# State-space scan on one core: the y products of two heads issued in one burst over both halves of the array's columns

## The chip, the cores and the metric

The kernel runs on one core of one Trainium2 chip. The metric is the device time of one execution in microseconds. The kernel before takes 3646.69 us, the median of three runs (3644.69 to 3654.62).

A core has five engines that run on their own and wait for each other by semaphores: PE (matrix products), DVE (element-wise vector work), ACT (activation functions), POOL (more element-wise work) and SP (which here only issues DMAs). PE reads its operands from the on-chip memory SBUF and writes to the accumulator memory PSUM, which has eight banks of 512 fp32 columns over 128 partitions.

## What is computed

The program is a chain of two model halves with state-space, attention, delta-rule and feed-forward layers on a sequence of 528 tokens (16 of them meta tokens). The change is in the first layer, the state-space mixer. Of the reference, cut to what matters:

```python
a_cs = jnp.cumsum(jnp.transpose(dt_c * a.reshape(G, E), (0, 3, 4, 1, 2)), axis=-1)
decay_in = jnp.exp(jnp.where(causal, a_cs[..., :, None] - a_cs[..., None, :], -jnp.inf))
cb = jnp.einsum('bclgn,bcsgn->bgcls', c_c, b_c)
y_diag = jnp.einsum('bgcls,bgecls,bcsgep->bclgep', cb, decay_in, xdt)
...
y = (y_diag + y_off).reshape(b, nc * Q, SSM_D_INNER)[:, pf:pf + L]
y = y + (xs.reshape(b, L, SSM_HEADS, P).astype(f32) * d_skip.astype(f32)[:, None]).reshape(b, L, SSM_D_INNER)
hg = (y * jax.nn.silu(z.astype(f32))).reshape(b, L, G, SSM_D_INNER // G)
hg = hg * lax.rsqrt(jnp.mean(hg * hg, axis=-1, keepdims=True) + NORM_EPS)
```

There are 32 heads in 4 groups of 8; each head has 64 channels. The kernel doesn't cut the sequence into chunks: for each head it builds the whole causal matrix of weights (cb times decay, source token by target token) and multiplies it with the head's 64 channels of x. That is the y product.

## The kernel before, in words

The causal matrix is kept packed: five blocks of source tokens (128, 128, 128, 128 and 16 rows), each with only the target columns from its first token on, 1,360 columns in all. The buffer `dec` holds three such matrices; head hh uses buffer hh % 3. Two heads form a pair p = hh // 2 and share one 128-partition tile of the result: the even head's y lies in PSUM partitions 0 to 63, the odd head's in 64 to 127, in two banks (4 and 5 for even p, 2 and 3 for odd p). A y product has 64 stationary columns, so it uses one half of the array's columns, and which half follows from the partitions that it writes.

Per head hh the steps are these. All waits are on semaphores that count finished steps.

- PE, `bcast` (line 634, 4 instructions): spreads the head's cumulative log decay over the partitions, into banks 6 and 7 for even heads and 0 and 1 for odd ones. It waits until the exponentials of head hh - 2 are done.
- DVE, `log_decay` (line 827, 5 instructions): subtracts, clamps at zero and writes the log decay into `dec[hh % 3]`. It waits for the broadcast, and, since the buffer is that of head hh - 3, for y product hh - 3 (`ssd_y` at least hh - 2).
- ACT, `decay` (lines 730, 733, 734): the exponentials, partly from PSUM, partly in place.
- DVE, `weights` (lines 836 and 837): multiplies with the causal C-B product of the group. Its end releases `ssd_m`.
- PE, `y_product` (line 669, 7 products, each two instructions since the operands are fp32): waits for `ssd_m` at least hh + 1, and releases `ssd_y`.

Per pair, DVE's `take_y` (lines 845 and 851) adds the skip term and multiplies with the gate, and POOL squares the result (lines 911 to 917). Once per group: PE's `cb_products` (line 644, waits for y taken up to pair 4g - 2) and `x_transposes` (line 654, waits until DVE's `take_cb` has read the C-B product), DVE's `take_cb` (803, 806) and `take_x` (814, waits for all y products of the group before), PE's `group_sum` (line 679, waits for POOL's squares and for a taken y), ACT's `group_factor` (742, 745), and four times DVE's `group_full` (856) and `group_lo` (862) with ACT's `group_hi` (750) between.

Each engine runs its own hand-written order. PE, for head hh: broadcast of head hh + 2 (or, at a group's last head, the next group's C-B products), the group sum if hh is the fourth head of a group, y product hh, then at a group's last head the transposes and the broadcast. DVE, for head hh: log part of hh + 2, weighting of hh + 1 (at a group's last head: take C-B, weighting of hh + 1, take x, log part of hh + 2), and for even hh taking y of pair hh / 2 - 1, then at heads 4 to 7 of a group a `group_full` and, from head 5 on, a `group_lo` of the group before. ACT: exponentials of hh + 2, then the group's work. Behind the stage comes the output projection (`gemm`, line 265).

Of the kernel before, what the change touches and what calls it, by code (L numbers as in the profile page):

```python
# [39 lines left out]
HPG = SSM_HEADS // GROUPS  # L40
# [70 lines left out]
def build_program(nc, slabs, params, x_in, rel_in, consts_in, out):  # L111
    ctx = ExitStack()
    with ctx:
        sems = {}

        def S(name):
            if name not in sems:
                sems[name] = ctx.enter_context(nc.semaphore(name))
            return sems[name]
# [60 lines left out]
        ps = ctx.enter_context(nc.psum_tensor("ps", [P, 8, 512], F32))  # L180
# [24 lines left out]
        def halves(T):  # L205
            return ((0, 264), (264, 264)) if T == LA else ((0, SEQ),)
# [319 lines left out]
        def tiles_out(name):  # L526

            return 2 + TILE0[name] + TILES[name]
# [58 lines left out]
        dec = take("decay", 3, LPK)  # L587
        cbm = take("cb", LPK)
        x_tok = take("x_tok", 5, 512)
# [17 lines left out]
        def packed(i, t):  # L607

            return LOFF[i] + t - LBLK[i][0]

        def ssd_pe(pe):
            gemm(pe, "dt", xh, xl, LA, ready=(S("x_lo"), 0), norm=0)
            for name in ("bc", "xs", "z"):
                gemm(pe, name, xh, xl, LA)
            pe.wait_ge(S("tile_taken"), tiles_out("z"))
            pe.wait_ge(S("conv_used"), 2 + 24)

            pe.wait_ge(S("ssd_scan"), 1)
            for i, (s0, n, _) in enumerate(LBLK):
                pe.transpose(ps[0:n, 6, 32 * i:32 * i + 32], dt_rows[R32, s0:s0 + n], ident[R32, R32])  # L620
            for i, (s0, n, _) in enumerate(LBLK):
                mm = pe.transpose(ps[0:n, 7, 32 * i:32 * i + 32], a_rows[R32, s0:s0 + n], ident[R32, R32])
            mm.then_inc(S("ssd_rows_t"), 1)

            def bcast(hh):

                if hh == 0:
                    pe.wait_ge(S("ssd_tok"), 1)
                if hh >= 2:
                    pe.wait_ge(S("ssd_exp"), hh - 1)  # L630
                if hh % HPG == 1:
                    pe.wait_ge(S("ssd_xt_taken"), 5 * (hh // HPG) + 5)
                for bk, l0, n in HALF:
                    mm = pe.matmul(ps[:, 6 * (1 - hh % 2) + bk, 0:n], ident[R32, hh:hh + 1].to_broadcast((SSM_HEADS, P)),
                                   a_rows[R32, l0:l0 + n], start=True, stop=True)
                mm.then_inc(S("ssd_bc"), 1)

            def cb_products(g):
                if g:
                    pe.wait_ge(S("ssd_exp"), HPG * g)  # L640
                    pe.wait_ge(S("ssd_y_taken"), 4 * g - 1)
                for i, (s0, n, _) in enumerate(LBLK):
                    for bk, c, t, m in LBANK[i]:
                        mm = pe.matmul(ps[0:n, CB_BANK[bk], c:c + m], bc_t[:, g, s0:s0 + n], bc_t[:, GROUPS + g, t:t + m],
                                       start=True, stop=True)
                mm.then_inc(S("ssd_cb"), 1)

            def x_transposes(g):
                pe.wait_ge(S("ssd_cb_taken"), g + 1)
                for i, (s0, n, _) in enumerate(LBLK):  # L650
                    if i == 4:
                        pe.wait_ge(S("ssd_xt_taken"), 5 * g + 1)
                    for f in range(4):
                        mm = pe.transpose(ps[0:n, CB_BANK[i % 4], P * f:P * f + P], X[:, 4 * g + f, s0:s0 + n], ident[:])
                    mm.then_inc(S("ssd_xt"), 1)

            def y_product(hh):
                p, po, e = hh // 2, 64 * (hh % 2), hh % HPG
                yb = 4 if p % 2 == 0 else 2
                if hh % 2 == 0 and p >= 2:  # L660
                    pe.wait_ge(S("ssd_y_taken"), p - 1)
                if e == 4 and hh > HPG:
                    pe.wait_ge(S("ssd_gln"), hh // HPG)
                if e == 0:
                    pe.wait_ge(S("ssd_xt_taken"), 5 * (hh // HPG) + 5)
                pe.wait_ge(S("ssd_m"), hh + 1)
                for i, (s0, n, _) in enumerate(LBLK):
                    for bk, c, t, m in PIECES[i]:
                        mm = pe.matmul(ps[po:po + 64, yb + bk, c:c + m], x_tok[0:n, i, 64 * e:64 * e + 64],
                                       dec[0:n, hh % 3, packed(i, t):packed(i, t) + m], start=i == 0,  # L670
                                       stop=(bk, i) in ((0, 1), (1, 4)), skip_group_check=True)
                mm.then_inc(S("ssd_y"), 1)

            def group_sum(g):
                pe.wait_ge(S("ssd_gsq"), 7 * (g + 1))

                pe.wait_ge(S("ssd_y_taken"), 4 * g + 5 if g + 1 < GROUPS else 15)
                for k, (c, m) in enumerate(halves(LA)):
                    mm = pe.matmul(ps[:, 4 + k, 0:m], ones[:, 0:P], gsq[g % 2][:, c:c + m], start=True, stop=True)
                mm.then_inc(S("ssd_gsum"), 1)  # L680


            bcast(0)
            cb_products(0)
            x_transposes(0)
            bcast(1)
            for hh in range(SSM_HEADS):
                g, e = hh // HPG, hh % HPG
                last_of_group = e == HPG - 1 and g + 1 < GROUPS
                if last_of_group:  # L690
                    cb_products(g + 1)
                elif hh + 2 < SSM_HEADS:
                    bcast(hh + 2)
                if e == 3 and g:
                    group_sum(g - 1)
                y_product(hh)
                if last_of_group:
                    x_transposes(g + 1)
                    bcast(hh + 2)
            group_sum(GROUPS - 1)  # L700
            pe.wait_ge(S("ssd_exp"), SSM_HEADS)
            pe.wait_ge(S("ssd_gln"), GROUPS)
            pe.wait_ge(S("ssd_y_taken"), 16)
            gemm(pe, "ssd_out", hg_hi, hg_lo, LA, ready=(S("hg_lo"), 0))
# [995 lines left out]
        def finish_dve(dve):  # L1700
            stats_dve(dve, 9, SEQ)
            for kt in range(KT):
# [6 lines left out]
        mlp0 = mlp_parts(0, 6, 6, 7, (7, "dn_norm_2", 0))  # L1709
        mlp1 = mlp_parts(1, 8, 8, 9, None)  # L1710
        parts = [(ssd_pe, ssd_dve, ssd_act, ssd_pool), ffn0, (sb_pe, sb_dve, sb_act, sb_pool), ffn1,
                 (nothing, join_dve, join_act, nothing), (rel_pe, rel_dve, rel_act, rel_pool), mlp0,
                 (dn_pe, dn_dve, dn_act, dn_pool), mlp1, (nothing, finish_dve, lambda e: stats_act(e, 9, SEQ), nothing)]
# [159 lines left out]
```

## Time and profile before

| | |
|---|---|
| median of the runs | 3646.69 us |
| span of the profiled execution | 3649.7 us |
| PE busy (products) | 3307.7 us, 91% |
| DVE busy | 1953.0 us, 54% |
| ACT busy | 1090.0 us, 30% |
| POOL busy | 395.7 us, 11% |
| first broadcast of the scan starts at | 303.50 us |
| first y product starts at | 319.03 us |
| last take_y starts at | 494.49 us |
| output projection starts at | 502.44 us |

The profile is of one execution; its span is the time from the first to the last instruction, and no time outside it is shown. Busy times of PE contain the depth of its pipeline, so a product that starts every 0.23 us can be shown with 0.39 us: spacing is read from starts. Weight loads are a row of their own (PEld) and overlap the products. The chain of waits that ended last is put to PE for 57% of the span, most of that to the projections of line 265 (42%); in the scan stage it shows no more than the last group sum, so that stage is read from the order of time.

### The profile page before, as it was taken

The numbers are of one execution on the slowest core, as the hardware profiler recorded it, in microseconds if no ns is written. First come the engines' busy times: TensorE is split into PE (matmuls) and PEld (weight loads), VectorE is DVE, ScalarE is ACT, GpSimd is POOL, SyncE is SP. The second block draws the span as 40 slices with busy tenths as digits, with TensorE's granted clock in tenths as the row PEclk, the third lists the DMA queues.
The fourth block names the chain that finished last, engine by engine and source line by source line (L and its number), as shares of the span: only waits on it lengthen the run. The fifth ranks groups of instructions, "written<-read, shape, count | busy, mean of one in ns | idle before, by whom it ended". The sixth has DMA issues, their size and how long they took to land.

```text
span 3649.7 us, 49964 instructions
## 1 busy us (share of the span) xinstructions
PE 3307.7 (91%) x19456; PEld 2815.8 (77%) x19456; DVE 1953.0 (54%) x2842; ACT 1090.0 (30%) x1693; POOL 395.7 (11%) x446
## 2 busy tenths in 40 slices
PE   6997889899998888989997988899999988799998
PEld 6995579899998555889995844688876677778886
DVE  5746864655743222575565344544466666664444
ACT  3223442322222554232222123222223433222221
POOL 2000221000100111200004000200020122220002
PEclk9998989999998777999998989999999998899999
DMA  3220012232332000223332310233332200013332
GB/s 114 81 87 18 1 36 86 75 92 87 92 92 64 1 1 1 64 75 92 86 87 64 97 35 24 64 92 98 92 92 81 74 14 1 1 54 91 95 95 81
DMA packets 64335, 235.00 MB, mean 64 GB/s; under 512 B 7248, under 2 KB 7248, under 8 KB 63952
## 3 DMA queue, kind: packets, MB, share of 16 engines
q1 hardware_dynamic: 62928, 229.05, 21.1%
q0 software_dynamic: 1280, 4.20, 0.5%
q8 instruction: 88, 1.44, 0.2%
q14 instruction: 39, 0.32, 0.0%
HBM read 231.12 MB, written 2.10 MB: 64 GB/s over the span
## 4 chain that ended last, share of the span: by engine, by line
PE 57%; DVE 14%; ACT 7%; issue 6%; POOL 1%; DVEq 1%; ACTq 0%; POOLq 0%
PE ps L265 42%; DVE conv_acc L307 5%; ACT w_high L227 3%; PE ps L961 2%; PE ps L968 2%; PE ps L1161 1%; PE ps L1159 1%; DVE conv_acc L304 1%; PE ps L950 1%; PE ps L1181 1%; PE ps L1407 1%; PE ps L1402 1%; DVE t L419 1%; DVE rvar L376 1%; PE ps L1410 1%
## 5 line engine op out<-in xcount | busy, mean ns | idle before, releaser
L265 PE MATMUL ps<-x_hi,w_high 128*128 128x264 f32 (+1 forms) x3416 | 896.1, 320 | 97.6 <-DVE x_lo L318 45.7
L265 PE MATMUL ps<-x_lo,w_high 128*128 128x264 f32 (+1 forms) x3416 | 886.1, 318 | 0.0
L265 PE MATMUL ps<-x_hi,w_low 128*128 128x264 f32 (+1 forms) x3416 | 884.5, 317 | 0.0
L232 DVE TENSOR_TENSOR w_low<-w_raw,w_high 128x1024 fp32r<-128x1024 f32 x426 | 560.2, 1315 | 272.6 <-ACT w_high L227 271.5
L265 PEld LDWEIGHTS ps<-x_hi,w_high 128*128 128x128 f32 x3416 | 566.2, 189 | 167.5 <-issue 75.1
L227 ACT ACTIVATE w_high<-w_raw 128x1024 fp32r<-128x1024 f32 x426 | 445.8, 1050 | 590.1 <-DMA w_raw<-in_slabs 579.0
L265 PEld LDWEIGHTS ps<-x_lo,w_high 128*128 128x128 f32 x3416 | 564.6, 189 | 43.5 <-issue 1.9
L265 PEld LDWEIGHTS ps<-x_hi,w_low 128*128 128x128 f32 x3416 | 564.9, 189 | 42.4
L265 PE MATMUL ps<-mid_hi,w_high 128*128 128x264 f32 (+1 forms) x1472 | 425.2, 335 | 26.9 <-DVE mid_lo L404 20.6
L265 PE MATMUL ps<-mid_lo,w_high 128*128 128x264 f32 (+1 forms) x1472 | 425.8, 336 | 0.0
L265 PE MATMUL ps<-mid_hi,w_low 128*128 128x264 f32 (+1 forms) x1472 | 424.2, 335 | 0.0
L329 DVE TENSOR_TENSOR h<-ps,h 128x512 f32<-128x512 f32 (+1 forms) x144 | 100.5, 698 | 420.6 <-PE ps L265 420.6
L265 PEld LDWEIGHTS ps<-mid_hi,w_high 128*128 128x128 f32 x1472 | 253.1, 191 | 59.5 <-DVE mid_lo L404 21.9
L265 PEld LDWEIGHTS ps<-mid_lo,w_high 128*128 128x128 f32 x1472 | 252.5, 191 | 27.9
L265 PEld LDWEIGHTS ps<-mid_hi,w_low 128*128 128x128 f32 x1472 | 252.7, 191 | 27.2
L307 DVE SCALAR_TENSOR_TENSOR conv_acc<-conv_in,par,conv_acc 128x528 f32<-128x528 f32 (+1 forms) x320 | 246.5, 770 | 46.7 <-DVE conv_acc L304 3.8
L356 POOL TENSOR_TENSOR sqa<-h 128x528 f32<-128x528 f32 (+1 forms) x10 | 12.8, 1279 | 1512.2 <-DVE h L329 1476.1
L961 PE MATMUL ps<-sb_softplus,consts 16*16 16x16 f32 (+2 forms) x192 | 83.9, 534 | 54.4 <-POOL sb_softplus L1105 54.4
L360 POOL TENSOR_TENSOR sqb<-h 128x528 f32<-128x528 f32 (+1 forms) x70 | 105.1, 1502 | 193.8 <-DVE h L329 191.8
L294 DVE TENSOR_TENSOR conv_in<-ps,rstd 128x528 f32<-128x528 f32 (+1 forms) x136 | 95.3, 701 | 55.6 <-PE ps L265 53.5
L496 ACT ACTIVATE mid_hi<-t 128x512 f32 x64 | 40.6, 634 | 263.7 <-DVE t L476 263.7
L314 ACT ACTIVATE x_hi<-h,par 128x528 fp32r<-128x528 f32 (+1 forms) x72 | 51.0, 728 | 228.4 <-DVE h L329 215.7
(315 smaller groups left out, 3657.3 us busy)
## 6 DMA issues: line engine op xcount, KB each, us to landing
w_raw<-in_slabs SPq DMA_DIRECT2D x426, 512.0 KB, 3.6
rel_bias<-in_rel POOLq DMA_DIRECT2D x16, 256.0 KB, 3.6
h<-in_x SPq DMA_DIRECT2D x1, 2112.0 KB, 8.9
out_y<-h SPq DMA_DIRECT2D x8, 256.0 KB, 2.1
consts<-in_consts SPq DMA_DIRECT2D x1, 1032.0 KB, 13.3
par<-in_params SPq DMA_DIRECT2D x1, 346.5 KB, 9.3
```

Of the source, the lines that this page charges most:

```text
L227: act.activation(w_high[:, n % RING, :], w_raw[:, n % RING, :], ACT.Copy).then_inc(S("w_hi"), 1)
L232: dve.tensor_tensor(w_low[:, n % RING, :], w_raw[:, n % RING, :], w_high[:, n % RING, :].bitcast(F32), ALU.subtract).then_inc(S("w_lo"), 1)
L265: mm = pe.matmul(ps[:, 2 * tslot + k, 0:n], w, a[:, kb, c:c + n], start=first, stop=fin)
L294: op = dve.tensor_tensor(cut(dst, T), src, cut(rstd[:, 0:T], T), ALU.mult)
L304: dve.tensor_scalar(acc, src[:, off:off + T], wcol(0), None, ALU.mult).then_inc(S("conv"), 1)
L307: dve.scalar_tensor_tensor(acc, src[:, off + k:off + k + T], wcol(k), acc, ALU.mult, ALU.add).then_inc(S("conv"), 1)
L314: act.activation(xh[:, kt, 0:T], hv(kt, T), ACT.Copy, scale=col(gain, gk + kt)).then_inc(S("x_hi"), 1)
L329: dve.tensor_tensor(cut(hv(u, T), T), ps_tile((TILE0[name] + u) % 2, T), cut(hv(u, T), T), ALU.add).then_inc(S("tile_taken"), 1)
L360: pool.tensor_tensor(sqb[:, 0:T], hv(kt, T), hv(kt, T), ALU.mult).then_inc(S("sumsq"), 1)
L496: act.activation(mh[:, bass.ds(j + 4 * i, 1), 0:SEQ].rearrange("p a t -> p (a t)"), t1[:, j % 2, 0:SEQ], ACT.Square).then_inc(S("mid_hi"), 1)
L961: mm = pe.matmul(ps[0:n, b0 + bk, c:c + m], neg_tri[0:n, 0:n], sp_t[0:n, hh % 2, packed(i, t):packed(i, t) + m], start=False, stop=True, s ...
L968: mm = pe.matmul(ps[0:n, b0 + bk, c + a - t:c + m], neg_ones[0:nj, 0:n], sp_t[0:nj, hh % 2, packed(j, a):packed(j, a) + t + m - a], start= ...
```

## The change

`y_product(hh)` becomes `y_products(p)`, called at the odd head of a pair. For each piece it issues the even head's product and then the odd head's, so that successive products lie in opposite halves of the array's columns. It waits for the weights of both heads (`ssd_m` at least 2p + 2), and releases `ssd_y` by 2 at its end. Nothing changes on the other engines, in the buffers or in the other waits. The whole diff:

```diff
--- before.py
+++ after.py
@@ -654,22 +654,24 @@
                         mm = pe.transpose(ps[0:n, CB_BANK[i % 4], P * f:P * f + P], X[:, 4 * g + f, s0:s0 + n], ident[:])
                     mm.then_inc(S("ssd_xt"), 1)
 
-            def y_product(hh):
-                p, po, e = hh // 2, 64 * (hh % 2), hh % HPG
-                yb = 4 if p % 2 == 0 else 2
-                if hh % 2 == 0 and p >= 2:
+            def y_products(p):
+
+                yb, e = 4 if p % 2 == 0 else 2, 2 * p % HPG
+                if p >= 2:
                     pe.wait_ge(S("ssd_y_taken"), p - 1)
-                if e == 4 and hh > HPG:
-                    pe.wait_ge(S("ssd_gln"), hh // HPG)
+                if e == 4 and 2 * p > HPG:
+                    pe.wait_ge(S("ssd_gln"), 2 * p // HPG)
                 if e == 0:
-                    pe.wait_ge(S("ssd_xt_taken"), 5 * (hh // HPG) + 5)
-                pe.wait_ge(S("ssd_m"), hh + 1)
+                    pe.wait_ge(S("ssd_xt_taken"), 5 * (2 * p // HPG) + 5)
+                pe.wait_ge(S("ssd_m"), 2 * p + 2)
                 for i, (s0, n, _) in enumerate(LBLK):
                     for bk, c, t, m in PIECES[i]:
-                        mm = pe.matmul(ps[po:po + 64, yb + bk, c:c + m], x_tok[0:n, i, 64 * e:64 * e + 64],
-                                       dec[0:n, hh % 3, packed(i, t):packed(i, t) + m], start=i == 0,
-                                       stop=(bk, i) in ((0, 1), (1, 4)), skip_group_check=True)
-                mm.then_inc(S("ssd_y"), 1)
+                        for z in range(2):
+                            mm = pe.matmul(ps[64 * z:64 * z + 64, yb + bk, c:c + m],
+                                           x_tok[0:n, i, 64 * (e + z):64 * (e + z) + 64],
+                                           dec[0:n, (2 * p + z) % 3, packed(i, t):packed(i, t) + m], start=i == 0,
+                                           stop=(bk, i) in ((0, 1), (1, 4)), skip_group_check=True)
+                mm.then_inc(S("ssd_y"), 2)
 
             def group_sum(g):
                 pe.wait_ge(S("ssd_gsq"), 7 * (g + 1))
@@ -693,7 +695,8 @@
                     bcast(hh + 2)
                 if e == 3 and g:
                     group_sum(g - 1)
-                y_product(hh)
+                if hh % 2:
+                    y_products(hh // 2)
                 if last_of_group:
                     x_transposes(g + 1)
                     bcast(hh + 2)
```

## Rows read from the trace of the kernel before

**Rows 1.** Busy time by engine over the scan stage (us, then instructions), last granted clock, DMA.

```profile
303.40:501.30 197.90, 164.97 (x720) 106.03 (x720) 165.04 (x358) 85.32 (x250) 40.45 (x28) 0.88 0.00 1
```

**Rows 2.** Waits in the same stage: total us, times, longest us.

```profile
DVE ssd_decay L827 <- PE ps L634: 17.7, 13, 2.0
...
PE ps L669 <- DVE ssd_decay L837: 9.4, 8, 1.9
```

**Rows 3.** Order of time in group 0 (start us, us, engine, line): heads 1 and 2.

```profile
324.43 2.70 PE L669 MATMUL ps<-ssd_decay,ssd_x_tok 128*64 128x256 f32 x14
...
327.06 1.15 PE L634 MATMUL ps<-sqb,consts 32*128 32x256 f32 x4
...
328.25 1.42 DVE L827 TENSOR_SCALAR ssd_decay<-ps,ssd_a_tok 128x128 f32<-128x128 f32 x5 [0.74 <-PE ps L634]
329.60 1.53 DVE L836 TENSOR_TENSOR ssd_decay<-ssd_decay,ssd_cb 128x1344 f32<-128x1344 f32 x1
...
331.15 0.87 DVE L845 SCALAR_TENSOR_TENSOR mix_x<-mix_x,par,ps 128x256 f32<-128x256 f32 x2
331.54 0.20 ACT L734 ACTIVATE ssd_decay<-ssd_decay 16x16 f32<-16x16 f32 x1
```

**Rows 4.** Order of time: last weighting instruction of heads 1, 7, 9, 15, 17, 23, 25, 31.

```profile
323.25 0.16 DVE L837 TENSOR_TENSOR ssd_decay<-ssd_decay,ssd_cb 16x16 f32<-16x16 f32 x1
...
346.90 0.16 DVE L837 TENSOR_TENSOR ssd_decay<-ssd_decay,ssd_cb 16x16 f32<-16x16 f32 x1
...
363.86 0.15 DVE L837 TENSOR_TENSOR ssd_decay<-ssd_decay,ssd_cb 16x16 f32<-16x16 f32 x1
...
392.88 0.15 DVE L837 TENSOR_TENSOR ssd_decay<-ssd_decay,ssd_cb 16x16 f32<-16x16 f32 x1
...
411.98 0.15 DVE L837 TENSOR_TENSOR ssd_decay<-ssd_decay,ssd_cb 16x16 f32<-16x16 f32 x1
...
441.52 0.15 DVE L837 TENSOR_TENSOR ssd_decay<-ssd_decay,ssd_cb 16x16 f32<-16x16 f32 x1
...
460.43 0.16 DVE L837 TENSOR_TENSOR ssd_decay<-ssd_decay,ssd_cb 16x16 f32<-16x16 f32 x1
...
488.36 0.15 DVE L837 TENSOR_TENSOR ssd_decay<-ssd_decay,ssd_cb 16x16 f32<-16x16 f32 x1
```

**Rows 5.** Order of time on PE at the end of group 0.

```profile
350.58 2.70 PE L669 MATMUL ps<-ssd_decay,ssd_x_tok 128*64 128x256 f32 x14
...
353.20 2.61 PE L654 MATMUL ps<-consts,mix_x 128*128 128x128 f32 x20
```

**Rows 6.** Order of time: four places with y products after different PE waits.

```profile
344.30 2.67 PE L669 MATMUL ps<-ssd_decay,ssd_x_tok 128*64 128x256 f32 x14 [1.06 <-DVE ssd_decay L837]
...
407.31 4.31 PE L669 MATMUL ps<-ssd_decay,ssd_x_tok 128*64 128x256 f32 x14
...
418.23 4.35 PE L669 MATMUL ps<-ssd_decay,ssd_x_tok 128*64 128x256 f32 x14 [1.83 <-DVE ssd_decay L837]
...
485.81 6.88 PE L669 MATMUL ps<-ssd_decay,ssd_x_tok 128*64 128x256 f32 x28 [1.94 <-DVE ssd_decay L837]
```

**Rows 7.** Order of time: the group sum, and one scaling and split of the group before.

```profile
374.96 1.16 PE L679 MATMUL ps<-conv_acc,consts 128*128 128x264 f32 x4
...
388.78 0.75 DVE L856 SCALAR_TENSOR_TENSOR mix_x<-mix_x,par,rstd 128x528 f32<-128x528 f32 x1
...
389.46 0.69 DVE L862 TENSOR_TENSOR hg_lo<-mix_x,hg_hi 128x528 fp32r<-128x528 f32 x1
```

**Rows 8.** Weighting on DVE: group of the stage (busy us, mean ns), then ns min/median/max.

```profile
L836 DVE TENSOR_TENSOR ssd_decay<-ssd_decay,ssd_cb 128x1344 f32<-128x1344 f32 x32 | 53.8, 1683 | 1.9 <-ACT ssd_decay L734 1.5
...
L837 DVE TENSOR_TENSOR ssd_decay<-ssd_decay,ssd_cb x32: 154/154/1261, 313.7 to 488.4; 16x16 f32<-16x16 f32 x32
```

**Rows 9.** Order of time: the first products of the output projection on PE.

```profile
503.02 0.64 PE L265 MATMUL ps<-hg_lo,w_high 128*128 128x264 f32 x2
503.46 0.64 PE L265 MATMUL ps<-hg_hi,w_low 128*128 128x264 f32 x2
```

## The prediction

> **What bounds the kernel now.** I read three views of the scan stage. First the busy time over the stage: from the first broadcast to the last group sum it is 197.9 us, with PE and DVE both busy for 165 us of it [rows 1]. Two engines at 83% that each feed the other mean a pipeline, not one bound. Second, the waits: DVE waited 17.7 us for broadcasts and PE 9.4 us for weighted decays [rows 2], so each waits a little for the other. Third, the order of time. In the first group a y product follows its broadcast every 3.7 us, and while it runs DVE already makes the next head's decay (the log part, then the weighting) [rows 3]. That overlap holds the stage together: three decay buffers let DVE work one head ahead. From the third pair on, DVE's own work of a pair (two log parts of 1.35, two weightings of 1.55, and 1.5 for taking y, that is 0.87 [rows 3] and a gating that I take as long as a split, 0.7 [rows 7], together 7.3 us) is longer than PE's (two products of 2.63 and two broadcasts of 1.08, 7.4 us at the best clock, the same within a tenth). So a faster y product alone gives little: DVE would hold the pace.
>
> **Marker for the sum.** The end of the weighting (its small last instruction) of each pair's second head: that is what the burst will wait for. In the kernel before it falls at 323.41 for pair 0, 347.06 for pair 3, 364.01 for pair 4, 393.03 for pair 7, 412.14 for pair 8, 441.67 for pair 11, 460.59 for pair 12 and 488.51 for pair 15 [rows 4]. From the first to the last it is 165.1 us. Behind the last one, taking y, gating, the last group sum and the output product follow as they did: the last y is taken at 494.49 (the table of times), 6 us behind that marker, since DVE has other work first, and the last burst hides in that (this cover ends at a burst of 6 us).
>
> **The change part by part.** No instruction is added or removed: 28 per pair before, 28 after (each product is two). One semaphore increment of 2 takes the place of two of 1.
>
> (a) The lockstep. The log part of head 2p+3 writes the buffer of head 2p, and waits until y product 2p is done. Before, that is early. Now both products of pair p end together, so it waits for the whole burst. Behind that wait on DVE's queue stand the weighting of 2p+2, the log part of 2p+4 and the weighting of 2p+3, and for the last of these burst p+1 waits on PE. Nothing in that chain overlaps a burst any more. From burst end to next burst start: log 1.35, weighting 1.55, log 1.35, weighting 1.55 [rows 3], together 5.8, and 0.2 for the two hand-overs (a DVE start stands 0.04 behind the end of PE's broadcast in [rows 3]; the other way I take 0.15, an estimate), so 6.0. ACT's exponentials of head 2p+3 end 3.5 us behind the start of its log part (328.25 to 331.74) [rows 3] and are wanted after 4.25: hidden, by 0.75. The broadcast of 2p+4 runs under log and weighting, that of 2p+5 (1.15) starts at about 3.6 and ends before 6.0, at half the clock also: hidden. Taking y (1.5) and in later groups one group scaling fit under a burst. Call the burst B; an ordinary pair costs 6.0 + B.
>
> (b) Group ends. Before, between the weighting of head 7 and that of head 9: taking y, the next group's C-B products, y product 7 (350.58 to 353.20, that is 2.62), transposes, and so on [rows 4, 5]. After, the same chain, with B in the place of that 2.62. The wait of the C-B products for the taken y now has y product 6 queued behind it as well, which is in B. So the three transitions, 16.95, 19.11 and 18.92, become 14.33 + B, 16.48 + B and 16.29 + B.
>
> (c) Inside later groups. The group sum now stands ahead of a burst that both heads' products hang on. It waits for taking y (0.9) and takes 1.1 [rows 7]: 2.1 with a hand-over. And a scaling and a split of the group before (0.7 + 0.6) [rows 7] fall between the two log parts, 1.3. So pairs 4 to 7 cost 3 × 6.0 + 2.1 + 1.3 + 3B = 21.4 + 3B, pairs 8 to 11 as much. In the last group the log part of a 33rd head isn't there: 20.1 + 3B. The first group has neither: 18.0 + 3B.
>
> Sum from pair 0 to pair 15: 18.0 + 14.3 + 21.4 + 16.5 + 21.4 + 16.3 + 20.1 = 128.0, plus 15 B, against 165.1. The change breaks even at B = 2.5, less than one product of 2.63. It loses whatever the halves do; the question is how much.
>
> (d) What B is. No two neighbours of the trace use different column halves, so I bound it from both sides. None of it overlaps: two products back to back, 2.63 + 2.70 = 5.3 at the full clock (2.4 GHz), and 4.31 + 4.35 = 8.7 at half (1.2 GHz) [rows 6]; the only two that stand together took 6.88, the first slow and the second fast [rows 6]. All of it overlaps: one product's 2.70 plus the 0.2 by which the second half starts later, 2.9, and 4.35 + 0.3 = 4.6 at half. A gain beyond that is excluded, since each half must stream its own 1,360 columns in two passes. I take full overlap, because the read side has room: the 264-column products behind the stage start 0.22 apart at the slow clock (two in 0.44) [rows 9], a column in each cycle, where the fp32 columns of the y products take two.
>
> The Trainium skill bears on this. Its page "TensorEngine Tiling (Array Packing)", Theoretical Speedup, gives up to twofold for a dimension of at most 64, and the page "TensorE: Matmul & The Clock Gate", Part 3, measured 2.38 times for three column tiles; by these B is 2.9. The same part says that weight loads overlap running products only where the row groups differ. Both halves here use the same rows, so by that rule the change wouldn't do what it says and B is 5.3 or more. No run here shows either yet.
>
> (e) The clock. Products that followed a PE wait of 1.8 us or the transition's idle time ran at half the clock (4.31, 4.35), one that followed 1.06 us ran at full [rows 6]. After the change PE idles in each pair: of 8.9 us it works 2.9 and two broadcasts of 1.08, so it stands still for 3.8 us, most of it right ahead of a burst. I expect some 60% of the bursts at half the clock: B = 0.4 × 2.9 + 0.6 × 4.6 = 3.9.
>
> (f) DVE next to POOL. The weighting took up to 2.46 and its tail up to 1.26 where the median is 1.53 and 0.15 [rows 8]; that happened beside POOL's squares. My chain has the undisturbed durations. If as many remain, they cost up to 7 us over the stage (32 × 0.15 for the excess of the mean, 1,683 ns, and 2.2 for the tail); POOL's squares now start while DVE waits for the burst, so I take 2, with 0 and 7 as bounds.
>
> Forecast: 128.0 + 15 × 3.9 + 2 = 188.5, that is 23.4 more than 165.1. The span of the profiled execution, 3649.7, lies 3 above the median of the runs, 3646.7, and inside their spread; I add the difference to the median: **3670 us**. The other stages have the same instructions and the same order.
>
> **Rivals.**
> 1. No overlap of the halves. For: no row shows any overlap, and rule (row groups) above. Against: the room on the read side. PE is then busier and fewer bursts fall to the slow clock, say a third: B = 6.4, sum 224, +59, 3706 us. At full clock throughout +42, at half throughout +93.
> 2. Partial overlap, B about 5.0 with the clock mixed: 203, +38, 3685 us.
> 3. The other side, not slower to measure: overlap is full and the clock stays up, since a burst fills both halves of the array and does so once per pair. B = 2.9 and no POOL cost: 171.5, +6, 3653 us. It decides from B below 3.2 (128.0 + 48 = 176, +11, which is 0.3%, about what a measurement of this kernel can tell from no change). For: a wait of 1.06 us didn't lower the clock. Against: the idle time per pair is more than three times as long.
> 4. Faster by over 0.3% would need 154 in place of 128.0 + 15 B, so one of the waits in (a) not being there.
>
> **How the numbers follow.** Forecast (full overlap, clock mixed, 3658 to 3681) 0.50; rival 1 0.25; rival 2 0.08; rival 3 0.14; rival 4 0.03. The range 3652 to 3712 takes in the forecast, rivals 2 and 3 and two thirds of rival 1. Chances: faster 0.03; same 0.17 (rival 3 and the low edge of the forecast); slower 0.80.
>
> **What would show it.** In the profile after: DVE's log part of each odd head starting at the end of a burst, with DVE's wait for PE's y products, absent now, at some 1 to 2 us per pair; 6.0 us from burst end to next burst start in the first group; 28 y instructions in 2.9 or 4.6 us (overlap) or in 5.3 or 8.7 (none); a granted clock in the stage below the 0.88 of [rows 1]; exponentials and broadcasts never last. I am wrong if DVE runs its log part of an odd head under a burst, if the gap is far from 6.0, or if another stage moves by more than 3 us.

## The result, with the profile after

The changed kernel takes 3673.8 us (median of 4 runs, 3671.7 to 3677.1) against 3648.3 for the kernel before on the same chip: 1.0063 times, with a 95% interval of 1.0049 to 1.0077, or 25.6 us more. The forecast was 3670. Measured again later, on another occasion, it was 1.0082 times (1.0063 to 1.01), 29 us more.

Three rows of the changed kernel's profile, from two views: the page's span and busy times, and the scan stage (columns: window, its length, then busy us and number of instructions of PE, PEld, DVE, ACT and POOL, granted clock).

```profile
span 3675.4 us, 49964 instructions
...
PE 3288.6 (89%) x19456; PEld 2798.6 (76%) x19456; DVE 1949.6 (53%) x2842; ACT 1089.7 (30%) x1693; POOL 392.3 (11%) x446
...
303.40:530.00 226.60, 154.11 (x716) 96.92 (x716) 160.97 (x359) 84.76 (x249) 34.51 (x26) 0.66 0.00 1
```

The stage is longer, PE is busy for less of it (154 us, where it was 165), and its granted clock is 0.66 in place of the 0.88 of [rows 1]. DVE has the same work, 161 us. So the time has gone into waiting on both engines. The waits in that window (total us, times, longest us):

```profile
DVE ssd_decay L830 <- PE ps L670: 42.6, 12, 6.2
...
PE ps L634 <- ACT ssd_decay L737: 28.8, 12, 2.7
...
PE ps L644 <- DVE mix_x L848: 20.2, 3, 7.2
...
DVE ssd_decay L830 <- PE ps L634: 9.0, 7, 2.2
```

The first line was not there before: DVE's log part waits for y products, twelve times, 2.8 us per pair over the 15 pairs. DVE's wait for broadcasts fell from the 17.7 of [rows 2] to 9.0. One cycle of the first group shows the whole mechanism (order of time; start us, us, engine and line, count, and the wait in brackets).

```profile
324.99 0.15 DVE L840 TENSOR_TENSOR ssd_decay<-ssd_decay,ssd_cb 16x16 f32<-16x16 f32 x1
...
325.58 5.08 PE L670 MATMUL ps<-ssd_decay,ssd_x_tok 128*64 128x256 f32 x28
330.59 2.12 PE L634 MATMUL ps<-sqb,consts 32*128 32x256 f32 x4
...
330.78 1.42 DVE L830 TENSOR_SCALAR ssd_decay<-ps,ssd_a_tok 128x128 f32<-128x128 f32 x5 [5.64 <-PE ps L670]
332.13 1.54 DVE L839 TENSOR_TENSOR ssd_decay<-ssd_decay,ssd_cb 128x1344 f32<-128x1344 f32 x1
...
333.68 1.42 DVE L830 TENSOR_SCALAR ssd_decay<-ps,ssd_a_tok 128x128 f32<-128x128 f32 x5
334.32 2.12 PE L634 MATMUL ps<-sqb,consts 32*128 32x256 f32 x4 [1.61 <-ACT ssd_decay L737]
335.02 1.54 DVE L839 TENSOR_TENSOR ssd_decay<-ssd_decay,ssd_cb 128x1344 f32<-128x1344 f32 x1
336.49 0.15 DVE L840 TENSOR_TENSOR ssd_decay<-ssd_decay,ssd_cb 16x16 f32<-16x16 f32 x1
336.70 5.06 PE L670 MATMUL ps<-ssd_decay,ssd_x_tok 128*64 128x256 f32 x28 [0.25 <-DVE ssd_decay L840]
...
341.88 1.42 DVE L830 TENSOR_SCALAR ssd_decay<-ps,ssd_a_tok 128x128 f32<-128x128 f32 x5 [3.69 <-PE ps L670]
```

DVE stands still for 5.64 us under the burst, then makes two decays in a row (log, weighting, log, weighting), and PE can only start the next burst when the second is done. From the end of one burst, 330.66, to the start of the next, 336.70, it is 6.04 us; one pair later 6.14. A pair takes 6.04 + 5.08 = 11.12 us.

Other rows of the changed kernel in order of time, and the weighting by its source line (ns min/median/max):

```profile
359.47 4.98 PE L644 MATMUL ps<-bc_t 128*128 128x256 f32 x12 [5.85 <-DVE mix_x L848]
...
376.45 2.12 PE L634 MATMUL ps<-sqb,consts 32*128 32x256 f32 x4 [1.82 <-ACT ssd_decay L737]
378.50 4.70 PE L670 MATMUL ps<-ssd_decay,ssd_x_tok 128*64 128x256 f32 x28
...
390.13 2.10 PE L681 MATMUL ps<-conv_acc,consts 128*128 128x264 f32 x4 [1.14 <-DVE mix_x L848]
...
404.47 1.62 DVE L859 SCALAR_TENSOR_TENSOR mix_x<-mix_x,par,rstd 128x528 f32<-128x528 f32 x1
...
420.42 2.71 PE L670 MATMUL ps<-ssd_decay,ssd_x_tok 128*64 128x256 f32 x28
...
522.59 0.16 DVE L840 TENSOR_TENSOR ssd_decay<-ssd_decay,ssd_cb 16x16 f32<-16x16 f32 x1
...
L839 DVE TENSOR_TENSOR ssd_decay<-ssd_decay,ssd_cb x32: 1534/1536/1559, 313.1 to 521.1; 128x1344 f32<-128x1344 f32 x32
```

The prediction's marker went from 325.14 (pair 0) to 522.75 (pair 15): 197.6 us, against 165.1 before and 188.5 forecast. A burst takes 2.71 at the full clock and up to 5.08 below it; most lie between, at 4.0 to 4.7. The C-B products and the group sums, which stand behind PE waits of 5.85 to 7.15 and of 1.14 us, now run at half the clock as well. The C-B products of the kernel before, at the ends of its first two groups:

```profile
348.00 2.65 PE L644 MATMUL ps<-bc_t 128*128 128x256 f32 x12 [1.03 <-DVE mix_x L845]
...
393.98 4.34 PE L644 MATMUL ps<-bc_t 128*128 128x256 f32 x12 [2.32 <-DVE mix_x L845]
```

The chain of waits tells what the scan costs the whole kernel. Its two longest stretches of projection products are the output projection right behind the scan and the last feed-forward part (start us, us). First the changed kernel:

```profile
536.68 100.82 PE ps L265 x816
...
3310.82 346.56 PE ps L265 x1488
```

Then the kernel before in a second profile:

```profile
503.47 101.98 PE ps L265 x816
...
3276.87 346.56 PE ps L265 x1488
```

The scan ends 33.2 us later (34.2 against the first profile of before, where the same row starts at 502.44), and all that lies between the two rows takes 2774.1 in one and 2773.4 in the other. In the first profile of before that stretch took 2782.7, and over all profiles of this study it lay between 2773.4 and 2786.4 with no order that follows the edits. So the span of a single profile is good to some 10 us only. Inside the scan the same code differs less: the changed kernel's second profile ends its scan at 532.92, 29.5 us after the second profile of the kernel before, which fits the 29 between the medians measured with it. The marker needs 194.7 us in it, and 164.4 in the kernel before. Most of the 3 us by which the first profile has more are its first three bursts, which ran 2.4 us longer. The median of that first measurement, 25.6, is smaller than either profile of the scan says; that stays open.

### The profile page after: what moved, and what is told of

The parts are those of the page before. It is cut to its first block, busy times and chain, and to the rows that moved or that the text cites. A ratio compares the mean times of both kernels' runs of the same rounds, so it can differ in the third digit from the quotient of the medians.

```text
span 3675.4 us, 49964 instructions
## 1 busy us (share of the span) xinstructions
PE 3288.6 (89%) x19456; PEld 2798.6 (76%) x19456; DVE 1949.6 (53%) x2842; ACT 1089.7 (30%) x1693; POOL 392.3 (11%) x446
## 4 chain that ended last, share of the span: by engine, by line
PE 56%; DVE 14%; ACT 7%; issue 6%; POOL 1%; DVEq 1%; ACTq 0%; POOLq 0%
PE ps L265 42%; DVE conv_acc L307 5%; ACT w_high L227 3%; PE ps L964 2%; PE ps L971 2%; PE ps L1164 1%; PE ps L1162 1%; DVE conv_acc L304 1%; PE ps L953 1%; PE ps L1184 1%; PE ps L1410 1%; PE ps L1405 1%; DVE t L419 1%; DVE rvar L376 1%; PE ps L1413 1%
```

## The experiments

Every ratio is against the kernel before, run beside the kernel in question; the 95% interval is in brackets, and "more" is the difference of the two medians.

**Is it the overlap of halves?** Two kernels keep the bursts and their release and differ from the changed kernel only in the order or the place of the products. The first issues one head's 14 instructions and then the other's:

```diff
-                for i, (s0, n, _) in enumerate(LBLK):
-                    for bk, c, t, m in PIECES[i]:
-                        for z in range(2):
+                for z in range(2):
+                    for i, (s0, n, _) in enumerate(LBLK):
+                        for bk, c, t, m in PIECES[i]:
```

> The burst keeps its place and its waits, but issues all products of the even head and then all of the odd head, so that neighbours lie in the same half of the array's columns except at the one boundary. Theory (alternating halves overlap): the 28 instructions take about 5.3 us at the full clock and up to 8.7 at half, on average some 6.4, so 15 bursts add 15 x (6.4 - 4.2) = 33 us to the kernel after the change: about 3707 us. Rival (the halves don't matter, two heads' products in one burst simply stream faster than single ones): burst of 2.7 to 5.1 us as after the change, 3674 us.

Measured: 3715.2 us, 1.02 times (1.0183 to 1.0218), 8 more than expected. Its bursts in order of time:

```profile
433.90 5.35 PE L670 MATMUL ps<-ssd_decay,ssd_x_tok 128*64 128x256 f32 x28
...
450.08 7.45 PE L670 MATMUL ps<-ssd_decay,ssd_x_tok 128*64 128x256 f32 x28
```

5.35 us at the full clock is two single products; alternated it is 2.71. Its first fifteen bursts average 6.50 us against 4.16 in the changed kernel; that makes 15 × 2.34 = 35 us, and the output projection starts at 571.64, 35 us later. The second kernel alternates the heads as before, but sends the odd head's blocks 1 to 4 to the even head's half:

```diff
-                            mm = pe.matmul(ps[64 * z:64 * z + 64, yb + bk, c:c + m],
+                            mm = pe.matmul(ps[64 * (z if i == 0 else 0):64 * (z if i == 0 else 0) + 64, yb + bk, c:c + m],
```

> As after the change, the two heads alternate, but for source blocks 1 to 4 the odd head's products go to the even head's half of the columns (the odd head's y is left incomplete and the even head's gets a wrong sum; work and order are unchanged). Only source block 0, 528 of 1,360 columns, still alternates between halves. Theory (overlap needs the two halves): a burst of about 0.9 + 0.2 + 2 x 1.4 = 3.9 to 4.1 us at the full clock in place of 2.7, and about 7 at half in place of 5.1; some 15 to 25 us above the kernel after the change, 3690 to 3700 us. Rival (it is the alternation between two heads' independent results that overlaps, not the halves): burst as after the change, 3674 us.

Measured: 3705.7 us, 1.017 times (1.0154 to 1.0187), 6 above the expected range. In order of time, the fastest burst and the slowest:

```profile
489.44 4.19 PE L670 MATMUL ps<-ssd_decay,ssd_x_tok 128*64 128x256 f32 x28
...
544.31 7.06 PE L670 MATMUL ps<-ssd_decay,ssd_x_tok 128*64 128x256 f32 x28 [6.08 <-DVE ssd_decay L840]
```

Alternation by itself gives nothing where both products go to one half: the burst comes out between 2.71 and 5.35, since only the blocks that still alternate overlap. The halves do overlap, fully.

**Is it the release in pairs?** Here the kernel before keeps its single products where they were; only the increment of 1 behind each is replaced by one of 2 behind the odd head's:

```diff
-                mm.then_inc(S("ssd_y"), 1)
+                if hh % 2:
+                    mm.then_inc(S("ssd_y"), 2)
```

> The kernel before the change, each y product at its old place and on its own, but the buffers are released for both heads of a pair together, when the odd head's product ends. This is the release part of the change alone. Theory (the stage is 128 + 15 B, with B the time from the last weighting of a pair to the release of its buffers): B is now one product, 2.63 at the full clock and 4.3 at half; with a third of them slow 3.2, so 176 us from pair 0 to pair 15 in place of 165, 5 to 15 us slower than before: 3653 to 3663 us. Rival (the release doesn't matter, the loss comes from products that wait for both heads' weights and from the clock): within 3 us of the kernel before.

Measured: 3681.0 us, 1.0099 times (1.008 to 1.0117), 36 us more, where 5 to 15 had been expected. This one edit, with no burst at all, costs more than the whole change (26 and 29). Its order of time, waits and stage window:

```profile
332.69 0.16 DVE L838 TENSOR_TENSOR ssd_decay<-ssd_decay,ssd_cb 16x16 f32<-16x16 f32 x1
...
332.90 2.70 PE L669 MATMUL ps<-ssd_decay,ssd_x_tok 128*64 128x256 f32 x14 [2.06 <-DVE ssd_decay L838]
...
335.53 1.15 PE L634 MATMUL ps<-sqb,consts 32*128 32x256 f32 x4
335.59 0.16 DVE L838 TENSOR_TENSOR ssd_decay<-ssd_decay,ssd_cb 16x16 f32<-16x16 f32 x1
...
336.61 2.70 PE L669 MATMUL ps<-ssd_decay,ssd_x_tok 128*64 128x256 f32 x14
...
394.73 5.03 PE L669 MATMUL ps<-ssd_decay,ssd_x_tok 128*64 128x256 f32 x14 [4.64 <-ACT rvar L743]
...
DVE ssd_decay L828 <- PE ps L669: 45.2, 12, 5.5
...
PE ps L669 <- ACT rvar L743: 13.9, 3, 4.6
...
303.40:530.00 226.60, 174.89 (x718) 111.35 (x719) 161.59 (x358) 85.01 (x249) 37.26 (x28) 0.82 0.00 1
```

The even product starts when its decay is done (332.85), while DVE is still at the odd head's. The odd product follows it and a broadcast, and DVE waits for that. From the start of one even product to the next it is 342.53 − 332.90 = 9.63 us: two steps of DVE (2.9) and two products with a broadcast between them (2.63 + 1.08 + 2.63 = 6.34), 9.2, and the hand-overs. Before it was 7.9 (23.65 us for three pairs of the first group [rows 4]), in the changed kernel 11.12: the alternation takes out one product and a broadcast between products, and the fall of the clock (granted 0.82 here, 0.66 there) takes more than that back. By its marker this kernel needs 193.3 us, against 165.1 before and 197.6 for the changed one. Two things made it dearer than expected: from the second group on, the even products ran at 4.0 to 5.0 us, and three times the even product waited 4.64 us for the group's scaling factor, 13.9 in all, a wait that neither before nor the changed kernel has. Other even products of these groups wait 2.15 us for DVE in that place, so 2.5 of each 4.64, some 7.5 us in all, come from this wait and not from the release as such. So it shows that the release alone, with what it brings along, reaches this size, not that the same microseconds make up the cost of the change.

**Does a fourth buffer undo it?** The fourth decay buffer lies in memory that the stage uses otherwise only for a small constant and for POOL's temporary, which are moved; the log part then waits for head hh − 4 in place of hh − 3. Once on the changed kernel, once on the kernel before (the part of the edit that matters):

```diff
-                if hh >= 3:
-                    dve.wait_ge(S("ssd_y"), hh - 2)
+                if hh >= 4:
+                    dve.wait_ge(S("ssd_y"), hh - 3)
```

> The kernel after the change with a fourth decay buffer: the log part of head 2p+3 then waits for burst p-1 instead of burst p, so DVE can work while PE runs a burst. Theory (the third buffer's wait is what costs): DVE's waits for y products of 43 us shrink to below 12, the first group's period from burst to burst falls from 11.1 us to 8 or below, and the whole comes to 3640 to 3655 us, near the kernel before the change. Rival (the bursts cost by running at half the clock, or by standing behind both heads' weights, and not by the buffer): the period stays above 10 us and the time above 3665 us.

> The kernel before the change with the same fourth buffer and nothing else. Theory: no log part waited for a y product in that kernel, so the buffer gives nothing: within 5 us of 3648 us. Rival (a fourth buffer helps whatever the order of the products): 3640 us or less, and a gain seen with four buffers says nothing of the bursts.

Measured: 3658.5 us with the bursts, 1.0036 times (1.0024 to 1.0047), 14.5 more than before and 3.5 outside what I had expected; 3644.7 with the old order, 1.0004 (0.9994 to 1.0013). Order of time and waits of the kernel with the bursts:

```profile
324.19 3.91 PE L675 MATMUL ps<-ssd_decay,ssd_x_tok 128*64 128x256 f32 x28
324.30 1.42 DVE L835 TENSOR_SCALAR ssd_decay<-ps,ssd_a_tok 128x128 f32<-128x128 f32 x5 [0.55 <-PE ps L639]
...
332.25 3.90 PE L675 MATMUL ps<-ssd_decay,ssd_x_tok 128*64 128x256 f32 x28 [2.17 <-DVE ssd_decay L845]
...
DVE ssd_decay L835 <- PE ps L639: 24.7, 14, 3.7
```

DVE's log part now starts 0.11 behind the start of a burst, the wait for y products is gone, and a pair takes 8.06 us in place of 11.12. So the third buffer was what held DVE under each burst: the fourth takes back 11 to 15 us of the cost by the medians, 20 to 24 by the end of the scan (512.92, against 536.68 and, in the second profile of the changed kernel, 532.92), and gives the old order nothing. It is not all of it: the marker still needs 175.1 us, 10 more than before. DVE waits 24.7 us for broadcasts, 7.0 more than in [rows 2], since both broadcasts of a pair now stand behind a whole burst; and most bursts still run below the full clock. How the rest divides between these two was not measured.

**Can PE's clock be held up?** The changed kernel's granted clock suggested that a busier PE would get its bursts at 2.7 us. I gave PE work in its waits: the broadcasts issued twice (on the changed kernel, and on the one with four buffers), or four full-height products whose result is overwritten (again on both).

```diff
-                for bk, l0, n in HALF:
+                for bk, l0, n in HALF + HALF:
```

> The kernel after the change with every broadcast's products issued twice before it is released (the second pass writes the same values again). That adds 32 x 1.1 = 35 us of work on PE at the full clock, in places where PE now stands idle: idle time falls from 3.8 us to 1.6 us of a pair. Theory (the bursts run slowly because PE idles ahead of them): most of the 15 bursts fall from 4.2 us on average to about 3, granted clock in the stage up from 0.66 to 0.8 or more, and despite the added work the kernel is 5 to 15 us faster than after the change, 3660 to 3670 us. Rival (the clock follows the array's load and not PE's idle time, or the added work costs more than the clock gives): bursts stay above 4 us, 3680 us or more.

> Four decay buffers and the broadcasts twice. Theory (what is left of the loss with four buffers, 14 us, is mostly the half clock): 5 to 12 us faster than with four buffers alone, 3645 to 3655 us, bursts near 2.9 us. Rival (it is the broadcasts standing behind the burst, for which DVE waited 25 us): the doubled broadcasts make that worse, 3665 us or more.

```diff
+                for bk, l0, n in HALF:
+                    pe.matmul(ps[:, 6 * (1 - hh % 2) + bk, 0:n], neg_ones[:, 0:P], ones[:, 0:n], start=True, stop=True)
                 for bk, l0, n in HALF:
```

> The kernel after the change; ahead of each broadcast's products two more products of the same columns but with 128 rows and 128 stationary columns (constants, overwritten by the broadcast). As many instructions and columns as in the run with every broadcast twice, at the same places, but over the whole array; a broadcast uses 32 rows. Theory (the clock follows how much of the array works): bursts fall to about 3 us, the granted clock in the stage rises above 0.8, and the kernel takes 3660 to 3680 us, at least 20 us less than the 3703 of the run with doubled broadcasts. Rival (the clock follows only whether PE has work, or not this work at all): the same 3703 us within 8, bursts of 4 to 5 us.

> Four decay buffers and the same full-array filler. Theory (clock and buffer are two separate costs): bursts near 3 us, and 10 to 30 us less than four buffers with doubled broadcasts (3677): 3647 to 3667 us. Rival (with four buffers the broadcasts are on the chain, so any filler costs): 3670 us or more.

Measured, in the same order: 3703.3 us, 1.0139 (1.0115 to 1.0162); 3677.3, 1.007 (1.0052 to 1.0087); 3699.5, 1.0145 (1.0128 to 1.0162); 3679.4, 1.0089 (1.0075 to 1.0104). All four are slower than the kernel that they were made from. My theory missed in all four, and the rival's figure held in all four. PE in order of time around a burst, first with the broadcasts twice on the changed kernel:

```profile
346.21 2.06 PE L634 MATMUL ps<-sqb,consts 32*128 32x256 f32 x8 [1.70 <-ACT ssd_decay L737]
...
303.40:530.00 226.60, 183.36 (x787) 122.63 (x788) 145.77 (x338) 76.67 (x229) 28.63 (x22) 0.68 0.00 1
```

then with the full-height products on the changed kernel:

```profile
471.13 1.16 PE L634 MATMUL ps<-consts 128*128 128x256 f32 x4 [1.50 <-ACT ssd_decay L739]
472.21 1.15 PE L636 MATMUL ps<-sqb,consts 32*128 32x256 f32 x4
473.59 4.26 PE L672 MATMUL ps<-ssd_decay,ssd_x_tok 128*64 128x256 f32 x28 [0.23 <-DVE ssd_decay L842]
```

and with them on four buffers:

```profile
508.93 2.71 PE L677 MATMUL ps<-ssd_decay,ssd_x_tok 128*64 128x256 f32 x28 [0.99 <-DVE ssd_decay L847]
```

On the changed kernel PE was busy for 183 us of the window in place of 154 with either kind of work, the granted clock went from 0.66 to 0.68 (broadcasts twice) and 0.72 (full-height products), and a wait of 1.2 to 1.7 us remained in each pair. DVE's waits for broadcasts rose from 9.0 to 23.1 and 18.9 us, which is part of what these two kernels lost. The work ahead of the burst at 473.59 ran at its fast duration (1.15 and 1.16), and the burst still took 4.26. With four buffers and full-height products the granted clock was 0.79, against 0.72 with four buffers alone; the wait was 0.85 to 0.99 us, and from 340 us on, four of the five bursts behind such a wait took 2.71 (the fifth 4.26); the others inside groups took anything from 3.6 to 5.1. With four buffers and the broadcasts twice the granted clock was 0.67, and no burst inside a group came below 3.3. In both, DVE's waits for broadcasts rose from 24.7 us to 44.8 and 49.4, so the kernels lost by that. Whether the height of the filling work or the shorter wait behind it brought the four fast bursts was not separated. What it takes for a burst to run at full clock is not settled by these runs; they show only that work placed in part of the wait was not enough to make the kernel faster.

**Is the C-B burst's place at fault?** On four buffers, the last burst of a group is issued ahead of the next group's C-B products:

> Four decay buffers, and at a group's end the burst goes ahead of the next group's C-B products instead of behind them. Theory: the C-B products, which took 4.8 to 5.0 us at half the clock behind an idle PE, then follow a burst and take 2.6; PE's wait for the taken y (15 us in three places with four buffers) goes; 3 transitions x 2 to 3 us, so 3649 to 3653 us. Rival (the transition is held by DVE's chain of C-B take, x take and broadcasts): within 3 us of 3658 us.

Measured: 3670.5 us, 1.0059 (1.0037 to 1.0081), against 1.0036 (1.0024 to 1.0047) without this edit: the intervals overlap, so it is no better, and the end of its scan, 522.12 in place of 512.92, says worse. Neither the theory (3649 to 3653) nor the rival (within 3 of 3658) had it. PE in order of time:

```profile
403.94 4.97 PE L675 MATMUL ps<-ssd_decay,ssd_x_tok 128*64 128x256 f32 x28 [4.26 <-DVE ssd_decay L844]
408.83 2.68 PE L649 MATMUL ps<-bc_t 128*128 128x256 f32 x12
```

The C-B products did get the full clock at the second and third group end (2.68 twice, where they had 4.43 and 4.60; at the first 3.08 in place of 4.99), but PE now waits 4.26 us for the weighting ahead of the burst, a wait that nothing fills any more, and the slow clock has moved to the burst.

**How firm is the comparison?** Both kernels once more, unaltered:

> The changed kernel, unaltered, against the kernel before on the same chip, for the size. The scan stage of its profile is 34 us longer than before, yet the medians differ by 25.6 us. Theory (the stages behind the scan have the same work and differ by chance between executions): 25 to 34 us slower, and the stages behind the scan not 8 us shorter a second time. Rival (the later stages really gain 8 us from the shift in time): their length is again 2,774 us from the start of the output projection to the start of the last feed-forward part, where the kernel before has 2,783.

> The kernel before, unaltered: a second profile. The question is the length of the stages behind the scan, from the start of the output projection to the start of the last feed-forward part: 2782.7 us in the first profile of this kernel, 2774.1 in both of the changed one. If that length varies by chance, it comes out anywhere from 2774 to 2786 (the range over the profiles so far); if it belongs to the kernel, within 2 of 2782.7.

Measured: 3680.8 us, 1.0082 (1.0063 to 1.01), for the changed kernel and 3648.9 us, 1.0003 (0.999 to 1.0017), for the kernel before against its other runs. The stages behind the scan took 2774.1 us again in the changed kernel, as the rival had said; but then the kernel before came out at 2773.4, so their length varies from profile to profile and the change has no part in it. The changed kernel's scan ended at 532.92 this time, in its first profile at 536.68: 4 us apart with the same code; its first three bursts took 4.12, 4.16 and 4.14, where the first profile has 5.08, 5.06 and 4.64. No version that I ran beats the kernel before.

## Why the prediction held, step by step

**The bound and the marker** (right). DVE and PE fed each other, and the buffers set how far DVE could run ahead; three buffers and a pairwise release took that away, the fourth gave it back. One comparison in it was off by its own numbers: DVE's 7.3 us of a pair was called longer than PE's 7.4. The sum doesn't use it.

**(a) The lockstep gap** (right to 0.1): 6.0 forecast, 6.04 and 6.14 measured, with the same four DVE steps in it. The broadcast of head 2p+5 ended at 336.44, 0.26 ahead of the burst: hidden as foreseen, barely, since it ran at the half clock. The exponentials did hold up broadcasts (28.8 us of PE waits), and in two places that ended the gap, which the prediction had ruled out: the first bursts of the first two groups started behind a half-clock broadcast (376.45, then the burst at 378.50), 0.44 us after the marker in place of the usual 0.14, 0.6 us in both together.

**(b) and (c) Group ends and group sums** (mechanism right, terms too small). With the measured bursts put into the formula, the transitions should have been 17.6, 19.2 and 19.0 and were 19.5, 19.7 and 19.6. The C-B products had been taken at their old duration; behind waits of 5.9 to 7.2 us they took 4.98, 4.87 and 4.78 in place of 2.65, 4.34 and 4.16, 3.5 us in sum, of which the transitions show 3.0. The group sums took 2.10 in place of 1.16 [rows 7], 2.8 in sum. The prediction lowered the clock for the bursts alone. That is the piece of its reasoning that was wrong: what stands behind the same kind of wait on the chain gets the same clock.

**(d) The overlap** (right): 2.71 at the full clock, the duration of a single product. The forecast had 2.9. At the slow clock 5.08 stands where 4.6 was forecast. That term was mis-sized by its input: the 4.31 and 4.35 of [rows 6] were taken for products at half the clock throughout, but the kernel with the release in pairs has single products of 5.03 (behind waits of 4.64 us). So 4.3 was a product that the slow clock covered in part. The trace of before could have told: the granted clock is 0.59 over 407.4 to 411.5 us and over 418.3 to 422.5, where it is 0.50 over 325.7 to 330.5 in the changed kernel. The overlap is full at both levels: 2.71 against 2.70, 5.08 against 5.03. The Trainium skill's factor of two for a dimension of at most 64 ("TensorEngine Tiling (Array Packing)", Theoretical Speedup) agrees with the trace: 5.35 in turn against 2.71. The sentence on weight loads in the Trainium skill's "TensorE: Matmul & The Clock Gate", Part 3, from which the prediction took that equal row groups would rule the overlap out, does not hold here: both halves use the same rows and overlap all the same. The trace of before spoke against it too: over 324.5 to 327.0 us, inside a single product, 14 weight loads are busy for 1.59 us while PE is busy throughout.

**(e) The clock** (direction right, size too small). 60% of the bursts at half clock were forecast, B = 3.9. In fact no burst inside a group ran wholly at the full clock (3.99 to 5.08); only the last bursts of the first three groups, right behind the C-B products, came to 3.24, 2.71 and 2.71. The first fifteen average 4.16, which is 15 × 0.26 = 3.9 us more than forecast. That a wait of 1.06 us leaves the clock up was read from one row; in the same trace a y product behind a wait of 0.93 us (at 369.69) took 4.18.

**(f) POOL beside DVE** (wrong, in the other direction): 2 us were added, and the weighting now takes 1.534 to 1.559 us throughout, where it reached 2.46 before. POOL now meets DVE's scaling instead: one that starts with a square of POOL at 404.47 took 1.62 us where [rows 7] has 0.75, but it stands under a burst that DVE waits for anyway.

In sum: 128.0 + 62.4 for the bursts + 3.0 for the transitions + 2.8 for the group sums + 0.6 for the two broadcasts = 196.8; the 0.8 that is left to the measured 197.6 is less than 0.1 us for each of the twelve gaps inside groups. The stage grew by 32.5 where 23.4 was forecast, and by 30.3 in the second pair of profiles. So the mechanism was right, and the stage was undersized by 7 to 9 us. That the first medians differ by only 25.6, within 2.2 us of the forecast, is luck and no merit of the sum.

**Rivals.** No overlap of the halves would have given 3706; the kernel with the products in turn, which is that rival built, took 3715. The other rival, in which the clock stays up, had 3653: the clock fell. Partial overlap had 3685 with a burst of 5.0; the bursts average 4.16, and the two pairs of numbers in (d) leave nothing that doesn't overlap. Of the things to be seen in the profile one was badly sized: DVE's wait for y products was put at 1 to 2 us per pair and is 2.8, since the slow clock makes a burst longer by 1.3 to 2.4. And one sign of being wrong came up by itself: the stages behind the scan moved by 8.6 us (2782.7 to 2774.1), more than the 3 allowed, but they vary that much between profiles of one kernel (2782.7 and 2773.4 for the kernel before).

## What to carry to other kernels

Before work of two steps is batched into one burst, count the input buffers: a burst of n needs n buffers for itself and as many as the producer ran ahead, else the engines take turns; here that was four where there were three, and even with four the burst gained nothing. The price of that can be measured with one edit, signalling in batches while the work stays as it is, but look in its trace for waits that the edit adds of its own. And a faster burst on an engine that then waits can lose its gain to the engine's clock, with all other work that stands behind the same wait; put the half-clock duration into the sum for each of them, taken from a row behind a long wait, where the whole of the work is slow.

## What I had not expected of the hardware

Two products to different column halves of the array cost the same as one, at the full clock (2.71 against 2.70 us, for 28 and for 14 instructions) and at the slow one (5.08 against 5.03). The slow clock reaches narrow work as well: a broadcast took 2.12 where it takes 1.15, a group sum 2.10 where it takes 1.16. Filling part of PE's waits with other products, narrow ones or full-height ones, left the granted clock at 0.68 and 0.72 with three buffers, at 0.67 and 0.79 with four. And the clock of the same code differed between two profiles: the first burst took 5.08 us in one and 4.12 in the other.
